# An eight-core hybrid RWKV-7 / convolution / PEER layer: the first stage's scaling and splitting moved from GpSimd to VectorE with modulation tiles 12 to 15 first, and the mixer's constants and first group loaded on GpSimd's queue during the projection

**Profile.** The page is one execution under the profiler, slowest core; times in us unless marked ns, Lnnn a source line. Parts: engine busy times, 40 slices in busy tenths (PEclk is TensorE's granted clock), DMA queues, the critical chain, the costliest instruction groups (busy, mean ns, idle before and its releaser), DMA issues. The chain is left out here.

```text
span 2783.9 us, 61226 instructions; the slowest of 8 cores (2762.8 to 2783.9 us)
## 1 busy us (share of the span) xinstructions
PE 2371.8 (85%) x27526; PEld 1988.8 (71%) x27526; DVE 1346.6 (48%) x2377; ACT 620.8 (22%) x1068; POOL 502.6 (18%) x409
## 2 busy tenths in 40 slices
PE   5375999999874999999999986999697859999997
PEld 2255999999873888888888886999697824444443
DVE  5673777787533556455555652100111854444443
ACT  2122121122333534444443420000100100000001
POOL 0841000000001422322332220000000022232321
PEclk9687999999996999999999987999897979999998
DMA  9454666666553011011101005689585559999995
GB/s 305 162 185 151 219 252 251 242 237 250 198 171 86 33 47 45 6 46 47 30 20 47 6 7 179 231 279 295 183 295 187 182 196 339 341 338 337 338 339 197
DMA packets 108755, 507.93 MB, mean 182 GB/s; under 512 B 21200, under 2 KB 34768, under 8 KB 60624
## 3 DMA queue, kind: packets, MB, share of 16 engines
q1 hardware_dynamic: 77872, 317.76, 34.1%
q0 software_dynamic: 23040, 167.78, 17.6%
q10 hardware_dynamic: 7584, 18.48, 1.8%
HBM read 482.49 MB, written 21.50 MB: 181 GB/s over the span
## 5 line engine op out<-in xcount | busy, mean ns | idle before, releaser
L130 PE MATMUL kvr_ps<-h_hi,kvr_w_hi 128*128 128x320 f32 (+1 forms) x1280 | 309.0, 306 | 47.9 <-DVE kvr_w_lo L119 47.6
L2135 DVE CUSTOM_DVE_ANT_0 e_prod<-e_u,e_h_ps 128x1024 f32<-128x1024 f32 x160 | 195.4, 1221 | 278.6 <-DMA e_u<-in_u_tab,e_ids 264.8
L130 PE MATMUL kvr_ps<-h_lo,kvr_w_hi 128*128 128x320 f32 (+1 forms) x1280 | 305.5, 304 | 0.0
L130 PE MATMUL kvr_ps<-h_hi,kvr_w_lo 128*128 128x320 f32 (+1 forms) x1280 | 305.5, 304 | 0.0
L142 DVE CUSTOM_DVE_ANT_0 kvr_prod<-kvr_ada,cond_rows 128x2048 f32<-128x2048 f32 x128 | 292.8, 2287 | 2.2
L2066 PE MATMUL e_o_ps<-e_v,e_act 128*80 128x512 f32 x640 | 288.2, 593 | 0.2 <-DVE e_act L2126 0.2
L130 PEld LDWEIGHTS kvr_ps<-h_hi,kvr_w_hi 128*128 128x128 f32 x1280 | 221.7, 190 | 55.8 <-DVE kvr_w_lo L119 31.4
L1195 POOL TENSOR_TENSOR r_m_l<-r_m,r_masks 128x768 f32<-128x768 f32 x80 | 156.1, 1955 | 437.3 <-PE r_bank L794 205.5
L130 PEld LDWEIGHTS kvr_ps<-h_lo,kvr_w_hi 128*128 128x128 f32 x1280 | 222.5, 190 | 0.0
L130 PEld LDWEIGHTS kvr_ps<-h_hi,kvr_w_lo 128*128 128x128 f32 x1280 | 222.2, 190 | 0.0
L119 DVE TENSOR_TENSOR kvr_w_lo<-kvr_w_raw,kvr_w_hi 128x1024 fp32r<-128x1024 f32 x96 | 117.3, 1223 | 203.7 <-ACT kvr_w_hi L115 203.6
(11 more groups left out here) (338 smaller groups left out, 4112.8 us busy)
## 6 DMA issues: line engine op xcount, KB each, us to landing
own_w<-in_w_own SPq DMA_DIRECT2D x114, 1024.0 KB, 5.6
kvr_ada<-in_w_ada_rows SPq DMA_DIRECT2D x64, 1024.0 KB, 6.5
kvr_w_raw<-in_w_kvr SPq DMA_DIRECT2D x96, 512.0 KB, 7.2
fr_rows<-in_w_ada_rows SPq DMA_DIRECT2D x20, 1024.0 KB, 9.4
s_kv<-kvr_out ACTq DMA_DIRECT2D x32, 416.0 KB, 2.4
r_kv<-s_kv SPq DMA_DIRECT2D x32, 416.0 KB, 4.4
fr_ada<-in_w_ada_early SPq DMA_DIRECT2D x12, 1024.0 KB, 12.5
x_in<-in_x SPq DMA_DIRECT2D x16, 320.0 KB, 13.9
```

What stands on the lines that cost most here:

```text
L130: last = pe.matmul(out[:, bank, 0:t1 - t0], w, x[:, slot * UK + k, t0:t1], start=(slot == 0 and k == 0 and n == 0), stop=(slot == 1 and k ...
L2135: dve.tensor_tensor_reduce(prod[:], u[:, t % SLOTS, half * HALF_D:(half + 1) * HALF_D], h_ps[:, half, :], 1.0, 0.0, ALU.mult, ALU.add, sco ...
```

**Old kernel.**

- median of 3 runs: 2778.66 us (2777.42 to 2781.44)
- profiled execution, its own time: 2785.67 us
- span of its slowest core (core 2): 2783.9 us; all cores 2762.8 to 2783.9 us
- TensorE: 2371.8 us busy (85%), mean granted clock 0.931
- VectorE: 1346.6 us busy (48%)
- ScalarE: 620.8 us busy (22%)
- GpSimd: 502.6 us busy (18%)
- first stage: 0 to 242.1 us
- projection: 242.1 to about 830 us
- mixer: about 830 to about 1665 us

**Reference program.**

```python
sh1, sc1, gt1, sh2, sc2, gt2 = split(silu(c) @ w_ada + b_ada, 6)
h = rmsnorm(x, norm1_g) * (1 + sc1) + sh1            # first stage
u_b, u_c, u_x, r, k, v, wd, ad, gd, gate_a, gate_b = split(h @ w_in)
y_b = rwkv7(r, k, v, tanh(wd) @ w_up, ad @ a_up, ...)  # the mixer, 32 heads of 64
x = x + gt1 * ((sigmoid(gate_a) * conv_branch + sigmoid(gate_b) * y_b) @ w_mix)
x = x + gt2 * PEER(rmsnorm(x) * (1 + sc2) + sh2)     # top-16 experts of 16384, 8 heads
```

**Change tried.** In the first stage VectorE does `scale` and `split` of every tile; GpSimd keeps only the eight weight splits. The channel tiles go in the order 12 to 15, 0 to 11. `ORDER` is new; TensorE's parts and `low` are put in the new order; the sums of a chunk are copied by ScalarE behind `modulate` of tiles 13, 2 and 6. In the projection two tiles of r come first, then the 32 of k and v, then 14 of r. GpSimd issues the constants there, VectorE makes what is made from them ahead of `split_lo` of tile 9, and when six tiles are stored GpSimd loads group 0. Their buffers lie where the first stage had `ada`, `prod` and `sq`. The mixer starts without these loads. In the mixer each engine's wait for the constants is gone, and of the 12 things that VectorE made there 3 are left. In the diff's core the pieces are those of TensorE, ScalarE, GpSimd and VectorE in the first stage (tiles 5 to 8 and 9 to 11 of VectorE follow the pattern of 2 to 4, with `add_chunk(2)` between them and `split(11)` last), then GpSimd and VectorE in the projection, then the mixer and the order of the tiles:

```diff
+    SEQUENCE = [*range(MOD_PE, KT), *range(MOD_PE)]
+    ROWS = [*(m for k in range(MOD_PE, KT) for m in (KT + k, k)), *range(KT, KT + MOD_PE)]
+    CHUNK_BEHIND = (13, 2, 6)
+    ORDER = ("r0 x0 r1 x1 p0 x2 r2 x3 w0 r3 p1 r4 w1 r5 p2 r6 p3 r7 r8 w2 p4 r9 p5 r10 w3 p6 r11 p7 r12 w4 r13 p8 r14 w5 p9 r15 "
+             "p10 r16 w6 p11 r17 r18 w7 r19").split()
-    ORDER = ("r0 p0 x0 p1 r1 x1 p2 x2 r2 p3 x3 r3 w0 r4 p4 r5 w1 r6 p5 r7 p6 r8 p7 r9 w2 r10 p8 r11 p9 w3 r12 p10 r13 p11 w4 "
-             "r14 r15 w5 r16 r17 w6 r18 r19 w7").split()
...
 +            for n in range(4):
+                part(4 + n)
+                if n < 3:
+                    low(n)
+            turn(1)
+            low(3)
...
 +                modulate(k)
+                if k in CHUNK_BEHIND:
+                    copy_chunk(CHUNK_BEHIND.index(k))
...
 -            for k in range(KT):
-                scale(k)
...
-                split(k)
+            for u in range(N_W):
+                split_weights(u)
...
 +            scale(12)
+            scale(13)
+            scale_tile(14)
+            split(12)
+            shift_tile(14)
+            split(13)
+            scale(14)
+            scale(15)
+            scale_tile(15)
+            split(14)
+            shift_tile(15)
+            scale(0)
+            scale_tile(0)
+            split(15)
+            add_chunk(0)
+            scale(1)
+            scale_tile(1)
+            split(0)
+            for k in range(2, 5):
+                scale(k)
+                scale_tile(k)
+                split(k - 1)
+            add_chunk(1)
+            for k in range(5, 9):
...
 +                mi.load_constants(pool, io)
+                for s in range(2):
+                    pool.wait_ge(stored[s], 16 * 3 * PAIRS // 2)
+                mi.load_first_group(pool, io)
+                pool.wait_ge(mi.group_loaded, 16 * 5 * PAIRS)
...
             for r in range(N):
+                if mi and r == 8:
+                    mi.make(dve)
                 for slot in range(2):
...
 -            pe.wait_ge(const_loaded, 16 * CONSTS)
             pe.wait_ge(ready, READY)
...
-            load_k(0)
-            load_v(0)
             wait_dve(sync, 0, "e_h")
...
+            order = [*range(2 * NJ, 2 * NJ + PAIRS), *range(2 * NJ), *range(2 * NJ + PAIRS, 3 * NJ)]
```

More of the change, by code:

```diff
@@ L262, in _ @@
             pe.wait_ge(small_loaded, 16 * SMALL)
-            for n in range(4):
-                part(n)
-                for k in range(4 * n, 4 * n + 4):
-                    square_sum(k)
-            turn(0)
-            for c in range(1, N_CHUNKS):
-                for s in range(PARTS):
-                    part(PARTS * c + s)
-                    low(PARTS * (c - 1) + s)
-                turn(c)
-            for k in range(PARTS * (N_CHUNKS - 1), KT):
+            for k in range(8):
+                square_sum(k)
+            part(0)
+            for k in range(8, KT):
+                square_sum(k)
+            part(1)
+            low(12)
+            part(2)
+            low(13)
+            part(3)
+            turn(0)
+            low(14)
+            low(15)
+            for n in range(4):
+                part(4 + n)
[3 more added lines that the diff above has]
+            low(3)
+            for n in range(4):
+                part(8 + n)
+                if n < 3:
+                    low(4 + n)
+            turn(2)
+            for k in range(7, MOD_PE):
                 low(k)
@@ L386, in _, with tile @@
             dve.wait_ge(cond_done, 2)
-            n_shift = 0
-            for n, m in enumerate(ROWS):
+            def tile(m):
+                n = ROWS.index(m)
                 dve.wait_ge(row_loaded[n % ROW_SLOTS], 16 * (n // ROW_SLOTS + 1))
@@ new lines, in shift_tile, with add_chunk @@
+            def shift_tile(k):
+                tile(k)
+                dve.tensor_scalar(mod[:, k, :], mod[:, k, :], bias[:, k:k + 1], None, ALU.add).then_inc(shift_done, 1)
+            def add_chunk(c):
+                tiles = slice(TILES * c, TILES * (c + 1))
+                dve.wait_ge(turned, c + 1)
+                dve.tensor_tensor(mod[:, tiles, :], turned_ps[:, 2 * TILES * c:2 * TILES * (c + 1)].rearrange("p (m g) -> p m g", g=2),
+                                  bias[:, tiles, None].to_broadcast((P, TILES, 2)), ALU.add).then_inc(chunk_added, 1)
@@ new lines, in scale, with split @@
+            def scale(k):
+                dve.tensor_tensor(x[:, k, :], x[:, k, :], rstd[:], ALU.mult).then_inc(scaled, 1)
+            def split(k):
+                dve.wait_ge(hi_done, POSITION[k] + 1)
+                dve.tensor_tensor(h_lo[:, k, :], h[:, POSITION[k] % 2, :], h_hi[:, k, :].bitcast(F32), ALU.subtract).then_inc(lo_done, 1)
+            scale_tile(12)
+            shift_tile(12)
+            scale_tile(13)
+            shift_tile(13)
+            dve.wait_ge(rooted, 1)
+            dve.reciprocal(rstd[:], rstd[:]).then_inc(rstd_done, 1)
@@ L407, in _ @@
+            add_chunk(1)
+            for k in range(5, 9):
+                scale(k)
+                scale_tile(k)
+                split(k - 1)
+            add_chunk(2)
+            for k in range(9, MOD_PE):
+                scale(k)
+                scale_tile(k)
+                split(k - 1)
+            split(MOD_PE - 1)
             dve.wait_ge(amp_done, KT)
@@ L424, in in_scan_order, with project @@
             (bank, backward(own, own + OWN_S), slice(n + T_PROMPT, n + T_PROMPT + OWN_S)))
-def project(nc, io, name, dram, tiles, x_hi, x_lo, late=None):
+def project(nc, io, name, dram, tiles, x_hi, x_lo, order, late=None, mi=None):
     with ExitStack() as ctx:
         sem = lambda n: nc.alloc_semaphore(name + n)
-        ws = WeightStream(nc, ctx, name + "_w", dram)
+        ws = WeightStream(nc, ctx, name + "_w", dram, order)
         ps = ctx.enter_context(nc.psum_tensor(name + "_ps", [P, 2, 2, 512], F32))
@@ L561, in rwkv @@
+def rwkv(nc, io, mi, s_stored):
     W = UNITS * HEAD
@@ L2163, in program @@
         shift1, scale1, gate1, shift2, scale2, gate2 = (tiles(q) for q in range(6))
-        with ExitStack() as ctx:
+        with ExitStack() as mixer:
+            with ExitStack() as shared:
+                scratch = [shared.enter_context(nc.sbuf_tensor("fr_" + n, [P, *shape], F32))
+                           for n, shape in (("ada", (3, KT // 4 * 512)), ("prod", (D,)), ("sq", (2, NT)))]
+            mi = MixerInputs(nc, mixer)
+            ctx = mixer.enter_context(ExitStack())
             cond_rows = ctx.enter_context(nc.sbuf_tensor("cond_rows", [P, 2, D], F32))
```

209 lines of the change are left out of this document (97 added, 112 removed).

**After the run.** New time over old: 0.9899, so faster.

| | before | after |
|---|---|---|
| median of the runs on one chip | 2779.81 us (6 runs) | 2754.96 us (6 runs) |
| ratio, 95% interval | | 0.9899 [0.9878, 0.9920] |
| profiled execution, its own time | 2785.67 us | 2751.52 us |
| span of the slowest core; all cores | 2783.9; 2762.8 to 2783.9 us | 2749.8 (core 6); 2725.2 to 2749.8 us |

The change makes the kernel 1.0% faster, 28 us by the ratio. The forecast was 2732, so the gain is some 60% of the 46.9 us of its sum, and the time is nearly that of the rival "the first stage gives less" (2756); it lies 2 us under the top of the range. In one of the six executions before and two of the six after, cores ran at a lower granted clock and the time was over 1% longer; the medians hold them and the ratios leave them out.

A forecast was written before the change was run, and what follows sets the result against it. Chains through several engines bound the first stage; k and v looked TensorE-bound but waited for VectorE's weights. 39 + 21.9 - 7.5 - 3.5 - 3 = 46.9 us off 2785.7 gave 2738.8, as median 2732, range 2712 to 2757.

The forecast's parts named there:

- the first stage gives less: Rival: first stage from the reciprocal on gains only its lower bound of 15 us, giving 2756 us; chance 0.22.
- (b): First stage from the reciprocal on: VectorE is the chain, projection starts at 203.1, 39 us earlier, bounds 15 and 47.
- (a): First stage up to the reciprocal: r3 landed at 51.6, reciprocal ready at 60.6 instead of 65.5 us.
- (c): Projection's order: two r tiles first, with modulation rows made beside them, cost 7.5 us, bounds 5 to 10.
- Three times it must wait for a chunk: First stage: VectorE waits for chunk sums at splits 3, 7 and 14, 12.8 us in all.
- it has to follow the ring, 14.6: Projection: an r tile made with two modulation rows takes the weight-buffer cycle's 14.6 us instead of 6.7.
- (d): Projection: VectorE's 6.5 us of making the mixer's inputs costs 3.5 us, bounds 0 and 6.5.
- (e): Projection: 27 more transfers, 5.8 MB, cost 3 us, bounds 0 and 9.
- (f): Mixer's start: preparation begins near 831.6, TensorE having begun at 853.56 before; gain 21.9 us.
- Late constants: Rival, projection: making waits 18 us for 17 transfers that each must find VectorE free, giving 2750 us; chance 0.07.
- The projection costs nothing: Rival: order, making and transfers in the projection cost 3 us instead of 14, giving 2721 us; chance 0.17.
- Slower: Rival, first stage: VectorE's 104.2 us become 158.8 at its rate beside busy GpSimd, giving 2787 us; chance 0.03.

The follow-up runs named there:

- The experiment that moved it: Changed kernel with ScalarE rounding the next weight pair behind a tile's modulation, not ahead of it: 2754.30 us, ratio 0.9873 to the kernel before.
- all edits together: Changed kernel with k and v tiles first, making in four pieces, TensorE's parts ahead of low, weight rounding behind modulation: 2728.27 us, ratio 0.9818 to the kernel before.
- r behind: Changed kernel with the projection's old tile order, 32 of k and v, then 16 of r: 2745.39 us, ratio 0.9865 to the kernel before.
- constants later: Changed kernel, r tiles still ahead, GpSimd issuing the 17 constants behind tiles 0 and 2: 2754.50 us, ratio 0.9901 to the kernel before.
- the constants held behind tile 0: Changed kernel with all the order edits found, plus constants issued only when tile 0 is stored: 2733.22 us, ratio 0.9814 to the kernel before.
- mixer's loads alone: Changed kernel with the first stage of the kernel before: 2788.40 us, ratio 0.9994 to the kernel before.

**Why the prediction was partly right.**

The direction and the place of each gain and loss held, and the time fell just inside the range. The size of the likeliest case did not hold: 46.9 us were summed and the measured gain is 28 by the ratio, 32 in the means of the cores. The step with the largest miss is the wait of VectorE in the first stage, (b).

(a) *Up to the reciprocal.* Ready at 60.6 was forecast; over eight cores it began at 59.5 and was ready at 63.7, on core 6 at 67.0. VectorE began on r3 at 53.2 in the mean of the cores and at 56.6 on core 6, where 51.6 was forecast: the 329 GB/s of the earlier trace rows were taken for all cores, and the window above shows 286. The eight cores of that execution had 286 to 326, mean 308; before, all eight had 325 to 332. And GpSimd's first weight split fell beside r3 on seven cores and added 1.3 us in the mean, in a stretch where the forecast counted no disturbance. **3.1 us of the miss**, 1.6 of it from the loading. (The sum itself has a slip: 21.7 + 21.5 + 3 is 46.2 and not 47, so its own terms give 60.0. In (c), 30 tiles at 14.6 and the rest behind S+33.4 give S+593.4, 8.1 above 585.3 and not 7.5.)

(b) *From there.* Reckoned from the reciprocal's end to the last split, 124.2 was forecast and 129.1 measured. By terms: VectorE's own work 104.2, measured 101.4. Waits 14.0, measured 24.0. Disturbance by GpSimd 6, measured 3.6. The step that failed is "Three times it must wait for a chunk" taken as all of VectorE's waits but the last: ScalarE's queue was not followed, where rounding for `low` stands ahead of `modulate`. The experiment that moved it had 124.1, near the forecast, but by luck: waits 15.2, disturbance 7.7. The end, 18.3 from the last split to the first issue, was 18.1. **4.7 us of the miss**, both taken together.

On the disturbance: behind the reciprocal one multiply-and-reduce per core fell beside a weight split and took 3.79 for 2.29, and one or two of the short `amp` instructions took 1.64 for 0.22, as here on core 6:

```profile
161.10 2.96 POOL L369 TENSOR_TENSOR fr_w_lo<-fr_w_raw,fr_w_hi 128x768 fp32r<-128x768 f32 x1 [11.07 <-ACT fr_w_hi L310]
162.44 1.64 DVE L400 SCALAR_TENSOR_TENSOR fr_amp<-mod,fr_gain,fr_gb 128x2 f32<-128x2 f32 x1
```

The page "SBUF — State Buffer" of the Trainium skill, section "Who interferes with whom", has a VectorE instruction with two inputs in SBUF and a GpSimd instruction that reads SBUF exclude each other for a whole instruction, and these rows agree with that: the added time is 1.4 to 1.5 us of a split's 1.81, also for an instruction of 0.22, and the splits of 2.96, 3.29 and 3.93 us fit a wait of their own. The bound of 14.5 worked out from it was not reached because most splits fell into waits. The more waits are taken away, the more of it appears: 3.6, 7.7 and, with all edits together, 8.0.

A further 2.3 us is a matter of the base. I set 203.1 against the 242.1 of the slowest core; the mean of the cores before was 239.8. With 3.1 and 4.7 that makes the 10 us between 39 and 29.

(c) *The order of the projection.* 7.5 was forecast with bounds of 5 and 10; putting r behind gave 9.0 back. That the size came near is luck, as the way there was not right: "it has to follow the ring, 14.6" takes the ring as a steady period. Between 262 and 335 us TensorE waits 0.1 us before and 0.5 after, so there is no steady ring; the 14.6 was a mean over waits at single places. The first tile of k and v began 38.9 us behind the first issue (mean of the cores) where 33.4 was forecast, and 30.1 with the constants later: the lead was longer by the transfers that the forecast priced elsewhere. TensorE's lower clock was put at nothing; with it TensorE's busy time in the projection grew by 5.6 us.

(d), (e) *Making and transfers.* 3.5 and 3 were forecast, 6.5 in sum; with r behind the projection is 8.6 above the old one, and a part of that is TensorE's clock, not a wait. The contention of the constants with the first weights was named, yet sized at 3 and counted apart from (c). With r ahead the constants cost 7.4. The costs are not terms to be added: with both taken away, r behind and the constants held behind tile 0, the projection is 593.5 and not the 585 that 9.0 and 7.4 would give.

(f) *The mixer's start.* 21.9 forecast, 20.0 measured; the idle time left was forecast at about 5 and is 5.1. Nothing behind it changed (1923.0 and 1922.9), as forecast.

Of the rivals, "the first stage gives less" comes closest in time, with its own bound of 15 too low (29.0 measured). Late constants did not come about: on core 6 the last one landed at 245.3, and VectorE went from a modulation row into the making at 353.17 without a wait. That is 137 us behind the first issue, where the rival had reckoned with about 106. Its condition, transfers issued by GpSimd that find VectorE in the way, was hardly put to the test: while the 17 issues followed one another at about 0.55 us, VectorE ran a single instruction of 1.23 us. The ten issues of group 0, from 360.24, also followed one another at 0.53 us, and there VectorE was making a modulation tile. "The projection costs nothing" is refuted by 17.5 us. "Slower" is refuted by VectorE's work: 105 us with all that GpSimd added, where the rival had 158.8.

What stays between 28 and 32 us is the difference between one execution's mean and the slowest core over several, and within the interval of the ratio (22 to 34 us). Of the signs of being wrong, "if VectorE waited for rows in the first stage" came only ahead of the reciprocal, for r3, where (a) had such a wait too; behind it VectorE waited for none. Why the rate of loading fell was not tried.

**What to carry to other kernels.**

When work moves to an engine that becomes the chain, follow the queue of every engine that feeds it, instruction by instruction, also those that were idle and seemed free: an in-order queue in which something not urgent waits ahead of something urgent costs nothing until the rest gets faster. A load moved out of an idle gap into a busy stage can be paid for there; let it fall beside a tile that is long enough to cover what it delays. With the constants beside the projection's first loads, the projection took 601.7 us with two short tiles (r) first and 592.8 with the long ones (k, v) first. And compare stages by the mean over all cores, as single cores of one execution differ by as much as the edits give.

**What the runs showed of the hardware that was not expected.**

- From 22.4 to 54 us the transfers of the changed first stage went at two rates: on cores 0, 2, 4 and 6 at 286 to 296 GB/s, on cores 1, 3, 5 and 7 at 321 to 326. In all twelve profiles with this `ORDER` one core of each pair (0 and 1, 2 and 3, 4 and 5, 6 and 7) had 282 to 300 and the other 305 to 328, and which one it was changed. Before, all eight had 325 to 332, and with the mixer's loads alone, which has the old first stage, 323 to 329. The slower cores issued the projection's first load at 214.5 to 215.9 us, the faster ones at 204.9 to 207.2, which is most of the 10 us by which cores differ. The cause is open.
- An instruction of VectorE that takes 0.22 us took 1.64 beside a weight split of GpSimd, nearly the same 1.4 us more as one of 2.29 us (3.77 to 3.79).
- Halves of 0.5 MB of weights issued by SyncE at 223.63 were there only at 239.6 beside 3 MB issued by GpSimd, 16 us; with those 3 MB held back (constants later, core 6) the rounding of the second tile came 8.6 us behind the first (214.38 and 223.00) instead of 18.4.
- The mixer's first 16 matmuls took 5.88 us after 5 idle us and 6.54 after 26. The granted clock of the gap was 0.73 instead of 0.59. Some 21 us less of idle time went with only 0.7 us less for these matmuls.
